# A two-layer streaming encoder in split fp32: a quarter of each low weight half made by GpSimd in place of VectorE

### Which function is being tuned?

```python
def reference(x, p, ...):
    for i in range(DEPTH):                                        # DEPTH = 2
        x = _layernorm(DEEPNORM_ALPHA * x + FFN_RESIDUAL * _swiglu(x, ffn_w_in[i, 0], ffn_w_out[i, 0]), ...)
        mix = _token_mix(x, w_in[i], b_in[i], ...)                # 1024 -> 8968, four branches, gates, w_out
        x = _layernorm(DEEPNORM_ALPHA * x + mix, ...)
        x = _layernorm(DEEPNORM_ALPHA * x + FFN_RESIDUAL * _swiglu(x, ffn_w_in[i, 1], ffn_w_out[i, 1]), ...)
        e = jax.nn.sigmoid(x @ ple_gate_w[i] + ple_gate_b[i]) * (p[i] @ ple_w[i])
        x = _layernorm(DEEPNORM_ALPHA * x + e, ...)
    return x
```

### What does the change do?

From chunk 20 on, VectorE subtracts only the columns 0 to 1535 of a chunk, and GpSimd the columns 1536 to 2047. Four chunks whose columns are rearranged (`AT_BQ`) stay whole on VectorE, so 212 chunks are split. A semaphore `wlo_quarter` counts GpSimd's parts; TensorE and the load that takes over a slot of `raw` wait for it too. GpSimd's parts stand in its queue ahead of its waits for the layer norms and for the mLSTM scores: there it makes the parts of those chunks that VectorE has subtracted by that place in its own program (`split_at_norm`, `split_at_scores`). GpSimd's program moves behind VectorE's in the text, since it reads these two tables; the rest of it is as before.

```diff
+FIRST_QUARTERED = 20
+def quartered(c):
+    return FIRST_QUARTERED <= c and c % CHUNKS not in AT_BQ
+
+def quarters_up_to(c):
+    return sum(quartered(b) for b in range(c + 1))
...
+        split_at_norm, split_at_scores = {}, {}
         @block.sync
...
                 if c >= RAWS:
                     sp.wait_ge(wlo_made, c - RAWS + 1)
+                    if quarters_up_to(c - RAWS) > 0:
+                        sp.wait_ge(wlo_quarter, quarters_up_to(c - RAWS))
...
         @block.vector
...
-                nc.vector.tensor_tensor(wlo[:, slot, :], raw[:, source, :], whi[:, slot, :].bitcast(F32),
+                n = 3 * SLOT // 4 if quartered(c) else SLOT
+                nc.vector.tensor_tensor(wlo[:, slot, 0:n], raw[:, source, 0:n], whi[:, slot, 0:n].bitcast(F32),
                                         ALU.subtract).then_inc(wlo_made, 1)
...
                         link(ins)
+                        split_at_norm[nn, t] = made[0]
                         nc.vector.bn_aggr(mv[:, t, :], ...).then_inc(var_made, 1)
...
                 nc.vector.tensor_tensor(scT[:, :, 256:384], ...).then_inc(sc_made, 1)
+                split_at_scores[l] = made[0]
                 conv_taps(l, 10)
...
         @block.gpsimd
...
+            made = [FIRST_QUARTERED]
+            def quarters(upto):
+                while made[0] < min(upto, DEPTH * CHUNKS):
+                    c = made[0]
+                    made[0] += 1
+                    if not quartered(c):
+                        continue
+                    pool.wait_ge(whi_made, c + 1)
+                    slot, q = c % RING, slice(3 * SLOT // 4, SLOT)
+                    nc.gpsimd.tensor_tensor(wlo[:, slot, q], raw[:, c % RAWS, q], whi[:, slot, q].bitcast(F32),
+                                            ALU.subtract).then_inc(wlo_quarter, 1)
...
                     for t in range(TT):
+                        quarters(split_at_norm[nn, t])
                         pool.wait_ge(var_made, 2 * nn + t + 1)
...
                         if i == 0:
+                            quarters(split_at_scores[l])
                             pool.wait_ge(sc_made, l + 1)
                             pool.wait_ge(num_done, l + 1)
                         load_gb((nn + 1) // 4, (nn + 1) % 4)
...
         @block.tensor
...
-            def chunk_ready(c, j=0):
-                pe.wait_ge(wlo_made, c + 1 + RING * j)
+            def chunk_ready(c):
+                pe.wait_ge(wlo_made, c + 1)
+                if quarters_up_to(c) > 0:
+                    pe.wait_ge(wlo_quarter, quarters_up_to(c))
```

More of the change, by code:

```diff
@@ L331, in build @@
         wlo_made = sem("wlo_made")
+        wlo_quarter = sem("wlo_quarter")
         wif_cast = sem("wif_cast")
@@ L443, in _ @@
             sp.wait_ge(out_done, 48)
[L446 to L526, removed]
@@ L1285, in _, with link, load_gb, load_layer @@
                      base + CHUNKS)
+        @block.gpsimd
+        def _(pool):
+            step = [0]
+            def link(ins):
+                step[0] += 1
+                ins.then_inc(pool_step, 1)
+                pool.wait_ge(pool_step, step[0])
+            made = [FIRST_QUARTERED]
[9 more added lines that the diff above has]
+                                            ALU.subtract).then_inc(wlo_quarter, 1)
+            def load_gb(l, i):
+                for dst, src in ((g_bc, ln_g), (b_bc, ln_b)):
+                    pool.dma_start(dst[:, :], src[l, i:i + 1, :].to_broadcast([P, D])).then_inc(gb_in, 16)
+            def load_layer(l):
+                for par in range(2):
+                    a = 64 * par
+                    pool.dma_start(
+                        wbd[a:a + 64, :, a:a + 64],
+                        w_rg[l].rearrange("g (m q) i j -> q i (g m) j", q=2)[par]).then_inc(lay_in, 16)
+                pool.dma_start(wif[:, :, :], w_in[l].rearrange("(k p) n -> p k n", p=P)[:, :, C_I:C_I + 8]).then_inc(lay_in, 16)
+                pool.dma_start(bif[:, :], b_in[l:l + 1, C_I:C_I + 8].to_broadcast([P, 8])).then_inc(lay_in, 16)
+                pool.dma_start(cvb[:, :], b_in[l:l + 1, C_V:C_V + W].to_broadcast([P, W])).then_inc(lay_in, 16)
+                pool.dma_start(snk[:, :], sinks[l:l + 1, :].to_broadcast([P, 8])).then_inc(lay_in, 16)
+            nc.gpsimd.memset(ones_d[:, :], 1.0 / W).then_inc(ones_made, 1)
+            nc.gpsimd.memset(half[:, :], -0.5)
+            link(nc.gpsimd.memset(wbd[:, :, :], 0.0))
+            pool.wait_ge(wlo_made, 10)
+            for l in range(DEPTH):
+                prow = S[:, 2 + 3 * l:5 + 3 * l, 0:P]
+                def row(tile, a, n, src):
+                    pool.dma_start(prow[a:a + n, tile, :], src.rearrange("(r c) -> r c", c=P)).then_inc(rows_in[l], 16)
+                row(0, PC_IN, 30, b_in[l, 0:C_I])
+                row(0, PC_IN + 30, 40, b_in[l, D_A:N_IN])
+                for u in range(2):
+                    pool.dma_start(prow[PC_Q2:PC_Q2 + KW, 0, 64 * u:64 * u + 64],
+                                   b_in[l, B_Q + 256 * u:B_Q + 256 * u + 256].rearrange("(m d) -> m d", d=64)
+                                   ).then_inc(rows_in[l], 16)
+                row(0, PC_CW, 16, conv_w[l].rearrange("k c -> (k c)"))
+                row(0, PC_CB, 4, conv_b[l])
+                row(0, PC_RG, 8, b_rg[l].rearrange("g c -> (g c)"))
+                row(0, PC_LAM, 4, lru_lambda[l])
+                row(0, PC_DB, 4, dw_b[l])
+                row(0, PC_CG, 4, cln_g[l])
+                row(0, PC_CLB, 4, cln_b[l])
+                row(1, 0, TAPS * KW, dw_w[l].rearrange("k c -> (k c)"))
+                row(2, 0, 32, ln_g[l].rearrange("n c -> (n c)"))
+                row(2, 32, 32, ln_b[l].rearrange("n c -> (n c)"))
+            pool.dma_start(kc[:, K_ID + P:], consts[:, K_ID + P:]).then_inc(consts_in, 16)
+            load_gb(0, 0)
+            load_layer(0)
+            for l in range(DEPTH):
+                for i in range(4):
+                    nn = 4 * l + i
+                    for t in range(TT):
+                        quarters(split_at_norm[nn, t])
+                        pool.wait_ge(var_made, 2 * nn + t + 1)
+                        link(nc.gpsimd.tensor_scalar(rstd[:, t:t + 1], mv[:, t, 1:2], EPS, None, ALU.add))
+                        nc.gpsimd.tensor_tensor(rstd[:, t:t + 1], rstd[:, t:t + 1], half[:, 0:1],
+                                                ALU.pow).then_inc(rstd_made, 1)
+                    if i == 1:
+                        pool.dma_start(S[:, 3, 0:512].rearrange("p (t d) -> p t d", t=TT),
+                                       p[l, 0].rearrange("(t p) d -> p t d", p=P)).then_inc(p_in, 16)
+                        pool.dma_start(S[:, 4, :], ple_gate_b[l:l + 1, :].to_broadcast([P, D])).then_inc(pb_in, 16)
+                    if nn < 4 * DEPTH - 1:
+                        pool.wait_ge(xtok_made, 4 * (nn + 1))
+                        if i == 0:
+                            quarters(split_at_scores[l])
+                            pool.wait_ge(sc_made, l + 1)
+                            pool.wait_ge(num_done, l + 1)
+                        load_gb((nn + 1) // 4, (nn + 1) % 4)
+                    if i == 1:
+                        if l + 1 < DEPTH:
+                            load_layer(l + 1)
```

### What did one profiled run look like?

The page is one execution under the profiler, slowest core; times in us unless marked ns, Lnnn a source line. Parts: engine busy times, 40 slices in busy tenths (PEclk is TensorE's granted clock), DMA queues, the critical chain, the costliest instruction groups (busy, mean ns, idle before and its releaser), DMA issues.

```text
span 1422.7 us, 20787 instructions
## 1 busy us (share of the span) xinstructions
PE 1403.4 (99%) x8866; PEld 1256.9 (88%) x8866; DVE 1071.8 (75%) x1175; ACT 667.3 (47%) x653; POOL 53.7 (4%) x100
## 2 busy tenths in 40 slices
PE   9999999999999999999999999999999999999997
PEld 8888879999999788888878888899999998888885
DVE  5666687799788876667977566868997878766687
ACT  5444335664546443443444444347545464544441
POOL 0500000000000010000100000000000001000000
PEclk9999999999999999999999999999999999999999
DMA  8775545546554576554565565554456455656541
GB/s 270 255 234 178 180 170 172 174 151 205 171 154 161 183 235 217 194 191 170 167 226 188 201 194 185 178 178 149 157 199 175 153 177 183 225 179 205 200 157 59
DMA packets 168044, 263.18 MB, mean 185 GB/s; under 512 B 8958, under 2 KB 101456, under 8 KB 167952
## 3 DMA queue, kind: packets, MB, share of 16 engines
q1 hardware_dynamic: 163616, 249.66, 53.0%
q0 software_dynamic: 4336, 12.20, 2.8%
HBM read 260.77 MB, written 1.05 MB: 184 GB/s over the span
## 4 chain that ended last, share of the span: by engine, by line
PE 94%; DVE 4%; ACT 1%; issue 1%; DMA 0%; SPq 0%; DVEq 0%; ACTq 0%
PE ps L1396 20%; PE ps L1294 19%; PE ps L1296 18%; PE ps L1295 18%; PE ps L1398 10%; PE ps L1516 3%; PE ps L1327 1%; PE ps L1320 1%; PE ps L1322 1%; DVE wlo L785 1%; PE ps L1363 1%; ACT whi L551 1%; DVE big L869 1%; DVE stats L880 0%; DVE big L893 0%
## 5 line engine op out<-in xcount | busy, mean ns | idle before, releaser
L785 DVE TENSOR_TENSOR wlo<-raw,whi 128x2048 fp32r<-128x2048 f32 x230 | 522.1, 2289 | 206.7 <-ACT whi L551 206.4
L551 ACT CAST whi<-raw 128x2048 fp32r<-128x2048 f32 x230 | 437.8, 1911 | 363.3 <-PE ps L1296 248.3
L1396 PE MATMUL ps<-xhl,whi 128*128 128x512 f32 x1280 | 446.9, 392 | 0.5 <-DVE S L800 0.3
L1398 PE MATMUL ps<-xhl,wlo 128*128 128x256 f32 x1280 | 357.9, 280 | 0.0
L1294 PE MATMUL ps<-xhl,whi 128*128 128x256 f32 x1056 | 298.7, 283 | 0.0
L1296 PE MATMUL ps<-xhl,wlo 128*128 128x256 f32 x1056 | 296.2, 281 | 0.0
L1295 PE MATMUL ps<-xhl,whi 128*128 128x256 f32 x1056 | 296.2, 281 | 0.0
L1396 PEld LDWEIGHTS ps<-xhl,whi 128*128 128x128 f32 x1280 | 240.3, 188 | 54.7 <-issue 1.4
L1398 PEld LDWEIGHTS ps<-xhl,wlo 128*128 128x128 f32 x1280 | 240.5, 188 | 1.4
L1294 PEld LDWEIGHTS ps<-xhl,whi 128*128 128x128 f32 x1056 | 199.1, 189 | 1.3 <-issue 1.0
L1295 PEld LDWEIGHTS ps<-xhl,whi 128*128 128x128 f32 x1056 | 199.1, 189 | 0.2
(11 more groups left out here) (247 smaller groups left out, 1484.0 us busy)
## 6 DMA issues: line engine op xcount, KB each, us to landing
raw<-in_ffn_w_in SPq DMA_DIRECT2D x172, 512.0 KB, 5.0
raw<-in_w_in SPq DMA_DIRECT2D x140, 512.0 KB, 4.5
raw<-in_ffn_w_out SPq DMA_DIRECT2D x88, 512.0 KB, 4.2
raw<-in_w_br SPq DMA_DIRECT2D x32, 512.0 KB, 4.9
raw<-in_w_out SPq DMA_DIRECT2D x16, 512.0 KB, 4.6
raw<-in_ple_gate_w SPq DMA_DIRECT2D x16, 512.0 KB, 4.8
gv<-in_ln_g POOLq DMA_DIRECT2D x8, 512.0 KB, 4.8
b_bc<-in_ln_b POOLq DMA_DIRECT2D x8, 512.0 KB, 6.8
```

The lines of the kernel that those rows point to most:

```text
L551: nc.scalar.copy(whi[:, slot, :], raw[:, source, :]).then_inc(whi_made, 1)
L785: nc.vector.tensor_tensor(wlo[:, slot, :], raw[:, source, :], whi[:, slot, :].bitcast(F32), ALU.subtract).then_inc(wlo_made, 1)
L1396: nc.tensor.matmul(ps[:, 2 * q + u, :], w[:, k, u, P * q:P * q + P], xhl[:, :, 4 * kk + k, :], start=kk == 0 and k == 0, stop=False, skip_ ...
L1398: ins = nc.tensor.matmul(ps[:, 2 * q + u, 256:512], v[:, k, u, P * q:P * q + P], xh[:, 4 * kk + k, :], start=False, stop=kk == 1 and k == ...
```

### How long did it take before?

| | before |
|---|---|
| time, median of 3 | 1427.34 us (1425.16 to 1427.83) |
| profiled execution: its time, its span | 1424.88 us, 1422.7 us |
| granted TensorE clock, mean | 0.996 of full speed |
| TensorE busy | 1403.4 us (99% of the span) |
| VectorE busy | 1071.8 us (75%) |
| ScalarE busy | 667.3 us (47%) |
| DMA queue of the weights | 53.0% of the 16 engines' span |

### Faster or slower?

Slower: a run takes 0.62% more time than it did.

The changed kernel takes 1435.93 us (median of 4, 1434.12 to 1438.08) against 1427.59 us for the kernel before in the same rounds: a ratio of 1.0062, with a 95% interval of 1.0046 to 1.0077. It is slower by about 8 us, and the profiled span grew from 1422.7 to 1432.5 us.

The account below looks back on a forecast made before the run. The prediction took TensorE as the bound, busy for 1403.4 of 1422.7 us. It summed 1427.3 - 0.5 (relief at the norms) + 0.3 (extra waits) to 1427.1 us, no change, between 1423.5 and 1432.5.

Parts of the forecast that it names:

- VectorE keeps up with room to spare: Ahead of the chunk subtraction VectorE waits 206.4 us for ScalarE's casts, so it was taken to have room.
- Both engines read SBUF together: At the split chunks, shared SBUF reading may slow the subtraction; expected to stay hidden, with no time in the sum.
- the 121 counted: VectorE's busy time was to fall about 0.57 us in each of 212 chunks, 121 us, none on TensorE's path.
- the slower outcome: The prediction's outcome of a slower kernel, given a chance of 0.21, against 0.66 for no change.
- The relief: VectorE may reach a layer norm half a microsecond earlier: 0.5 us gained, bounded by two waits of 1.8 us in all.
- A wait was counted at its length: At the layer norms, the possible gain was bounded by the listed length of two TensorE waits, 1.8 us in all.
- The slower case of the prediction: At the norms, late GpSimd parts or SBUF sharing that stretches VectorE's chain add 9 us, ending at 1436 us.
- 16 issues of parameter loads: Behind the norms GpSimd's parts follow its parameter loads; TensorE waits out 16 issues of 0.56 us on average, 9 us.
- parts that come late: In the slower case, GpSimd's program order puts parts after parameter loads behind each norm, and TensorE waits.
- the one to two that were estimated: GpSimd's part of a chunk was to take one to two microseconds and be there in time.
- The 0.3 us for one more wait per chunk: One more wait per chunk in TensorE's queue was estimated as nearly free, 0.3 us in all.

### Why was the prediction wrong?

The main cause of the slowdown: GpSimd's subtraction and a VectorE operation with two SBUF inputs do not run at the same time, one stands still until the other is done, and in the mixers (the token-mixing parts of the two layers) VectorE's convolution taps are on the path to TensorE. One tap took 3.75 us instead of 0.47, as long as three of GpSimd's subtractions in a row. The mean of 240 taps rose from 479 to 581 ns, and TensorE got 8.8 us of new waits for what VectorE makes behind the taps: the product for the first branch and the sums over the channels. With GpSimd filling zeros in place of subtracting, with all its waits kept, the taps were back at 481 ns, the new waits were gone, and the kernel took 1417.5 us in place of 1435.9.

- **TensorE's waits come to under 10 us and VectorE waits 206 us for casts, so VectorE keeps up with room to spare.** The step that failed. It took a sum over the whole run for room in every stage. In the first mixer VectorE was done with the first branch's product 1.7 us ahead of TensorE (337.33 and 339.02 us); after the change it was done at 341.63, 4.3 us later, and TensorE, itself 0.5 us later, waited 2.2. With the split kept out of the mixers the time was 1426.1 us, as before, and with the split only in the mixers 1438.5 us. A list of waits shows where the limit was passed, not how near to it the other stages are.
- **"Both engines read SBUF together, which may slow the subtraction; with the room above this should stay hidden."** Named, but put at nothing in the sum and looked for in the wrong operation. With fills in place of GpSimd's subtractions VectorE's busy time fell by 104 us (1071.8 to 967.4), a little less than the 121 counted, in part since three quarters of a subtraction take 1757 ns and not 1717. With the subtractions it fell by 36 us (to 1036.2): 69 us came back as operations that stood still, 24 of them in the taps (240 x 102 ns). With GpSimd subtracting constants that nobody waits for, and VectorE doing all of its old work, the kernel took 1467.9 us. The Trainium skill has the rule, in SBUF — State Buffer, "Who interferes with whom": a VectorE instruction with two SBUF inputs contends with a GpSimd instruction that reads SBUF, and not with one that only writes it, and of the port pair that the two share it says "it's an exclusive lock". The traces agree on both: one tap of 3.75 us beside subtractions, 481 ns in the mean with the fills. Had it been read as a mechanism of this kernel, with the mixer's taps as the operations that it stops, the slower outcome would have been the likelier one.
- **The relief was counted at 0.5 us, bounded by the 1.8 us of waits for a layer norm's output.** Also too small, by a factor of near 20: relief without blocking is worth 9.3 us (1417.5 against 1426.8, with GpSimd filling zeros, which leaves a low quarter out of the products). The prediction passed over the 3.4 us that the list of waits puts down to "issue", as if nothing could end them. The trace of before, from 467 us, shows what did (start us, duration us, engine, line):

```profile
467.59 1.05 ACT L734 CAST xhl<-wide 128x1024 fp32r<-128x1024 f32 x1 [3.69 <-DVE wide L1226]
...
468.67 1.23 DVE L951 TENSOR_TENSOR xhl<-wide,xhl 128x1024 fp32r<-128x1024 f32 x1 [1.12 <-ACT xhl L734]
...
470.00 0.47 PE L1294 MATMUL ps<-whi,xhl 128*128 128x512 f32 x1 [1.81 <-issue]
470.97 0.63 PE L1294 MATMUL ps<-whi,xhl 128*128 128x512 f32 x1
472.25 0.63 PE L1294 MATMUL ps<-whi,xhl 128*128 128x512 f32 x1
```

  TensorE starts at 470.00, within 0.1 us of the end of VectorE's low half of the merged branches (468.67 + 1.23 = 469.90). The wait is for VectorE, at the end of each mixer. With the fills it is gone in both layers.
- **A wait was counted at its length.** It can cost more. Matmuls of 512 columns are 0.23 us apart in the trace before, but here three take from 470.97 to 472.25, 0.43 us each. The windows view before gives the reason (engines' busy times, then the granted clock, the third number from the right: 1.00, 0.57, 1.00):

```profile
468.00:470.00 2.00, 0.19 (x2) 0.03 (x1) 1.23 (x1) 2.00 (x2) 0.00 (x0) 1.00 1.04 368
470.00:474.00 4.00, 4.00 (x11) 3.17 (x12) 3.50 (x3) 0.44 (x1) 0.00 (x0) 0.57 0.17 49
474.00:478.00 4.00, 4.00 (x19) 3.21 (x18) 2.38 (x2) 2.81 (x2) 0.00 (x0) 1.00 0.81 258
```

  Right behind the wait the clock is at its lower level of 1.2 GHz for most of 4 us, so 1.8 us of waiting cost about 3.6 (what TensorE gains across this place with the fills, where the wait is gone). The same stands behind TensorE's wait for the first branch's product in the first layer after the change: from 341.7 to 346 us the granted clock was 0.60, and the ten matmuls behind the wait took 3.92 us up to the start of the next group (341.68 to 345.60), against 2.16 before, on top of the wait of 2.17. It isn't so behind every wait: in the second layer the wait for the same product was as long (2.17 us), and the granted clock stayed at 1.00 behind it (1050 to 1054 us), as it did behind the 1.5 us wait of before (1173 to 1177 us). So the length of a wait alone does not decide it, and what does is open.
- **The sum, as it came out.** Matching TensorE's instructions one by one between the traces, the new waits and the lower clock behind them put TensorE back by 4.2 us and 2.4 us at the first branch's product of the two layers, and by four times 1.1 to 1.4 us at the channel sums, 11.6 us in all. The relief at the end of the first mixer gave back 2.1. That leaves 9.5 of the span's 9.8 us.
- **The slower case of the prediction** had the right time, 1436 us, and half of the right reason: "sharing SBUF with GpSimd stretches VectorE's chain", but at the norms. TensorE's wait at the norms grew by only 0.4 us (1.8 to 2.2); the chain that was stretched is the mixer's. That the time fits is luck: its 9 us were counted from 16 issues of parameter loads. The other half, parts that come late, is not it. A part took 2.5 us in the mean, more than the one to two that were estimated, and yet with GpSimd's part made as late by five fills with zeros in a row the kernel took 1419.3 us. The 0.3 us for one more wait per chunk was not measured alone; with every new wait kept and the fills the kernel was faster than before, so it was not the loss.

One thing remains open. Whether the zeros themselves help TensorE was not tried on their own. The granted clock of the runs with fills (0.995 and 0.996) and TensorE's busy time (1401.6 and 1401.5 us, 1403.4 before) speak against it, and so does where the time was gained: of 6.7 us of span (1422.7 to 1416.0 with two fills) 5.3 came at the ends of the two mixers, where the waits went.

### What carries over to other kernels?

Before work is moved from VectorE to GpSimd, ask which of VectorE's operations with two SBUF inputs will run at that moment, and whether any of them is on the path; an idle GpSimd does not make its work free. Read room by stage, by following the chain of waits into each stage, and not from an engine's total idle time. A wait put down to "issue" is worth finding: look for what ended just before it on the other engines. And price a new wait of TensorE with the matmuls behind it too: they may run at the lower clock.

### What did the runs show of the hardware?

- GpSimd's subtraction of 512 fp32 columns took 1.28 us at its shortest and 2.53 us in the mean: the blocking goes both ways. One that began beside a row of taps took 3.64 us (from 439.73 us), while those taps ran at 0.47 to 0.48 us each.
- Three subtractions of GpSimd in a row let no tap in between: one tap waited them out, 3.75 us in the first layer and 3.37 in the second.
- A fill of the same columns took 0.53 us and held up none of the taps and subtractions. It wasn't free for all of VectorE: the convolution's eight first taps, which have one SBUF input of 128 x 256 and two scalars, took 410 ns in the mean before, 548 with two fills, 622 with five, and 673 beside the subtractions.
- VectorE's operations with one input in PSUM and one in SBUF went on at their old speed: the branch product with its gate took 1216 ns after and 1219 before, though 8 of its 12 ran beside a subtraction of GpSimd.
- Two waits of TensorE of 1.1 us left the granted clock as it was (1.00 from 420 to 453 us after). In the first layer it was at its lower level for most of the 4 us behind waits of 1.8 us (before) and 2.2 us (after); in the second layer it stayed at 1.00 behind waits of 1.5 us (before) and 2.2 us (after).
